# Scattering gate-scaled expert rows by addition onto the residual rows in memory, in place of stored result rows and gated sums

### What does this kernel compute?

```python
def hier_moe(h, w_rg, b_rg, w_re, b_re, w_eg, w_eu, w_ed):
    ...
    gates = p_grp * (top_p / jnp.sum(top_p, axis=-1, keepdims=True))
    eid = g_sel * EXPERTS_PER_GROUP + top_i
    ...
    def expert(args):
        xblk, e = args
        return (jax.nn.silu(xblk @ w_eg[e]) * (xblk @ w_eu[e])) @ w_ed[e]

    yb = lax.map(expert, (xb, block_e)).reshape(slots, D)
    y = jnp.zeros((N + 1, D), jnp.float32).at[buf_tok].add(yb.astype(jnp.float32) * buf_gate[:, None])
    return y[:N].astype(h.dtype)

def trunk_layer(...):
    ...
    x = x + jnp.concatenate([y_pool, y_conv], axis=-1) @ w_out + b_out
    hm = rms_norm(x, norm2_g).reshape(B * T, D)
    x = x + hier_moe(hm, w_rg, b_rg, w_re, b_re, w_eg, w_eu, w_ed).reshape(B, T, D)
```

### What does the change do?

The rows of y2 and the sums over them are gone. The gates are computed in the first pair of the loop, before the first results, and 18 matmuls of 128x128 by 128x48 spread them over the slots of all 48 blocks into a table. ScalarE multiplies by the slot's gate as it evicts the result, and GpSimd's scatter adds (`compute_op=ALU.add`) onto the rows of x2. x2 has 128 rows more, one for each lane, and an empty slot of lane p goes to row T + p with a gate of zero; so all 128 lanes of a block are scattered, where empty ones were left out before. A scatter waits until the one before it, of the other buffer, has landed. In the tail, x2 is loaded after the last scatter, one tile at a time, and squared at once. The router's one-hot tables also change: the row number is now a factor of the block table and no longer of the lane table, and both choices of a token have the same row number.

```diff
-        y2_dram = nc.dram_tensor("y2_scratch", [2 * T, D], F32).ap()
+
+        x2_dram = nc.dram_tensor("x2_scratch", [T + P, D], F32).ap()
...
+        hot_gate = ye[1][:, 0:2 * NT * NBLK].rearrange("p (s b) -> p s b", b=NBLK)
...
+                if t == 0:
+                    sp.wait_ge(gb_in, 32)
+                    sp.dma_start(x2_dram[T:T + P, :], bo_bc).then_inc(past_out, 16)
...
-            for s in range(2):
-                sp.wait_ge(x2_out[s], 16 * len(range(s, NT, 2)))
-            for t in (4, 5, 6, 7, 8, 0, 1, 2, 3):
-                if t % 2 == 0:
-                    sp.wait_ge(low_done, over(n_pairs - 1, (NP - 2 if t // 2 in LAST else RAWS) + t // 2))
-                sp.dma_start(x_in[t][0:ROWS[t], :], x2_dram[t * P:t * P + ROWS[t], :]).then_inc(f_x[t], 16)
+            sp.wait_ge(low_done, over(n_pairs - 1, NP - 1))
             sp.dma_start(gf_bc, norm_f_g.partition_broadcast(P)).then_inc(gf_in, 16)
-
-            def load_y2(t):
-                r = ROWS[t]
-                sp.dma_start(y_in[t % FB][0:r, :], y2_dram[2 * t * P:2 * (t * P + r), :]
-                             .rearrange("(p k) n -> p (k n)", k=2)).then_inc(f_in[t % FB], 16)
-
             sp.wait_ge(scat[0], 16 * n_pairs + 16)
             sp.wait_ge(scat[1], 16 * n_pairs + 16)
-            for t in range(FB):
-                load_y2(t)
             for t in range(NT):
-                if t + FB < NT:
-                    sp.wait_ge(f_acc, 2 * t + 2)
-                    load_y2(t + FB)
+                sp.dma_start(x_in[t][0:ROWS[t], :], x2_dram[t * P:t * P + ROWS[t], :]).then_inc(f_x[t], 16)
+            for t in range(NT):
...
+                act.wait_ge(gate_set, 2 * j + b + 1)
+                act.activation(ye[b], ye_ps, ACT.Copy, scale=gcur[:, b:b + 1]).then_inc(ye_done, 1)
...
-                act.wait_ge(f_acc, 2 * t + 2)
+                act.wait_ge(f_x[t], 16)
...
+                    for s in range(2 * NT):
+                        pe.matmul(gate_ps_tab, hots[s].bitcast(F32), hot_gate[:, s, :], start=(s == 0),
+                                  stop=(s == 2 * NT - 1))
                     slot_table("over", 0, 2 * NT)
...
-                dve.tensor_tensor(hot_own[:, a:b, :], iota[:, 0:E].unsqueeze(1).to_broadcast([P, 2, E]),
-                                  s_b[:, a:b].unsqueeze(2).to_broadcast([P, 2, E]), ALU.is_equal)
                 for s in (a, b - 1):
-                    ins = dve.tensor_scalar(hots[s], iota[:, :], lane[:, s:s + 1], tokv[:, s:s + 1], ALU.is_equal,
-                                            ALU.mult)
+                    dve.tensor_scalar(hot_own[:, s, :], iota[:, 0:E], s_b[:, s:s + 1], tokv[:, s:s + 1], ALU.is_equal,
+                                      ALU.mult)
+                for s in (a, b - 1):
+                    ins = dve.tensor_scalar(hots[s], iota[:, :], lane[:, s:s + 1], None, ALU.is_equal)
...
+            step(dve.tensor_scalar(past[:, :], tokv[:, 0:1], float(T), None, ALU.add))
...
-                step(dve.tensor_scalar(idx_f[:, 1, a:b], ix_ps[:, a:b], 0.0, FAR, ALU.is_equal, ALU.mult))
+                step(dve.tensor_scalar(idx_f[:, 1, a:b], ix_ps[:, a:b], 0.0, past[:, :], ALU.is_equal, ALU.mult))
                 step(dve.scalar_tensor_tensor(idx_f[:, 0, a:b], ix_ps[:, a:b], -1.0, idx_f[:, 1, a:b], ALU.add, ALU.add))
-                step(dve.tensor_copy(s_idx[:, 1 + a:1 + b], idx_f[:, 0, a:b]))
-                dve.tensor_scalar(g_idx[:, a:b], s_idx[:, 1 + a:1 + b], 1, None, ALU.logical_shift_right).then_inc(idx_done, 1)
+                dve.tensor_copy(idx[:, a:b], idx_f[:, 0, a:b]).then_inc(idx_done, 1)
+
+            def gates_own():
+
+                dve.wait_ge(past_out, 16)
+                dve.wait_ge(scat[1], 16)
+                dve.wait_ge(exp_done, 2)
+                step(dve.tensor_reduce(gtmp[:, 0, :], gdif[:, :, :], AX_X, ALU.add))
+                step(dve.tensor_scalar(gtmp[:, 1, :], edif[:, :], 1.0, None, ALU.add))
+                step(dve.tensor_tensor(gtmp[:, 0, :], gtmp[:, 0, :], gtmp[:, 1, :], ALU.mult))
+                step(dve.reciprocal(gates[:, :, 0], gtmp[:, 0, :]))
+                step(dve.tensor_tensor(gates[:, :, 1], gates[:, :, 0], edif[:, :], ALU.mult))
+                step(dve.tensor_tensor(s_b, gates_s, s_o, ALU.mult))
+                step(dve.tensor_tensor(s_b, gates_s, s_b, ALU.subtract))
+                dve.tensor_tensor(hot_gate[:, :, 0:E], Mx, s_b.unsqueeze(2).to_broadcast([P, 2 * NT, E]), ALU.mult)
...
+                over = hot_gate[:, :, E:NBLK]
+                step(dve.tensor_tensor(over, iota[:, E:NBLK].unsqueeze(1).to_broadcast([P, 2 * NT, OVERFLOW]),
+                                       s_b.unsqueeze(2).to_broadcast([P, 2 * NT, OVERFLOW]), ALU.is_equal))
+                step(dve.tensor_tensor(hot_over, over, tokv[:, :].unsqueeze(2).to_broadcast([P, 2 * NT, OVERFLOW]),
+                                       ALU.mult))
+                dve.tensor_tensor(over, over, gates_s.unsqueeze(2).to_broadcast([P, 2 * NT, OVERFLOW]),
+                                  ALU.mult).then_inc(hot_done, 1)
...
+                    gates_own()
...
+                    dve.tensor_copy(gate_tab[:, 0:NBLK], gate_ps_tab).then_inc(gate_done, 1)
...
-            def combine(t):
-                r, s = ROWS[t], t % FB
-                dve.wait_ge(f_x[t], 16)
-                dve.wait_ge(f_in[s], 16 * (t // FB + 1))
-                for k in range(2):
-                    dve.scalar_tensor_tensor(x_in[t][0:r, :], y_in[s][0:r, k * D:(k + 1) * D], gates[0:r, k, t:t + 1],
-                                             x_in[t][0:r, :], ALU.mult, ALU.add).then_inc(f_acc, 1)
-                    dve.wait_ge(f_acc, 2 * t + k + 1)
...
             def scatter(b, at):
-                pool.indirect_dma_start(out=y2_dram,
+                pool.indirect_dma_start(out=x2_dram,
                                         out_offset=bass.IndirectOffsetOnAxis(ap=at, axis=0),
+                                        in_=ye[b], in_offset=None, bounds_check=last_row, oob_is_err=True,
+                                        compute_op=ALU.add).then_inc(scat[b], 16)
+
+            pool.wait_ge(past_out, 16)
+            for b in range(2):
+                pool.indirect_dma_start(out=x2_dram,
+                                        out_offset=bass.IndirectOffsetOnAxis(ap=idx[:, NBLK:NBLK + 1], axis=0),
                                         in_=ye[b], in_offset=None,
                                         bounds_check=last_row, oob_is_err=False).then_inc(scat[b], 16)
...
             def store_rows(j, b, count=None):
                 pool.wait_ge(ye_done, 2 * j + 3 + b)
                 pool.wait_ge(scat[b], 16 * (j + 1))
-                pool.wait_ge(idx_done, 2)
-                pool.tensor_copy(cur[:, 2 + b:3 + b], s_idx[:, bass.ds(2 * j + 1 + b, 1)]).then_inc(cur_done, 1)
+
+                pool.wait_ge(scat[1 - b], 16 * (j + 1 + b))
+                pool.tensor_copy(gcur[:, b:b + 1], gate_tab[:, bass.ds(2 * j + 2 + b, 1)]).then_inc(gate_set, 1)
+                pool.tensor_copy(cur[:, 2 + b:3 + b], idx[:, bass.ds(2 * j + b, 1)]).then_inc(cur_done, 1)
                 pool.wait_ge(cur_done, 4 * j + (count or (6, 8)[b]))
                 pool.sem_inc(cur_seen, 1)
                 scatter(b, cur[:, 2 + b:3 + b])
...
+                    pool.wait_ge(gate_done, 1)
+                    for b in range(2):
+                        pool.tensor_copy(gcur[:, b:b + 1], gate_tab[:, b:b + 1]).then_inc(gate_set, 1)
```

More of the change, by code:

```diff
@@ L93, in trunk_kernel @@
         hm_dram = nc.dram_tensor("hm_scratch", [T, D], F32).ap()
-        x2_dram = nc.dram_tensor("x2_scratch", [T, D], F32).ap()
-        y2_dram = nc.dram_tensor("y2_scratch", [2 * T, D], F32).ap()
+        x2_dram = nc.dram_tensor("x2_scratch", [T + P, D], F32).ap()
         big = sb("big", [P, 2 * KD * T], F32R)
@@ L172, in trunk_kernel @@
         prod = r_s2[:, 0:2 * NT * E].rearrange("p (s e) -> p s e", e=E)
-        assert 2 * T < 4096 and NT == KD + 1 and 2 * KD * (T - D) >= KD * P and SEQ == KD * P
+        assert T < 4096 and NT == KD + 1 and 2 * KD * (T - D) >= KD * P and SEQ == KD * P
         hots = ([big[:, 2 * KD * D + i * P:2 * KD * D + (i + 1) * P] for i in range(KD)] +
@@ L191, in trunk_kernel @@
         ye = [g2_bc, bo_bc]
+        hot_gate = ye[1][:, 0:2 * NT * NBLK].rearrange("p (s b) -> p s b", b=NBLK)
         assert D + 2 * NT * E + FF <= SZ_S2 and (RAWS + 4) * HP <= SZ_V + SZ_U + SZ_H + SZ_W + SZ_S1 + SZ_T + D - 2 * E
-        FB = 6
         x_in = [arena[:, t * D:(t + 1) * D] for t in range(NT)]
         gf_bc = arena[:, NT * D:(NT + 1) * D]
-        y_in = [arena[:, (NT + 1 + 2 * s) * D:(NT + 3 + 2 * s) * D] for s in range(FB)]
-        junk_f = arena[:, (NT + 1 + 2 * FB) * D:(NT + 2 + 2 * FB) * D]
+        junk_f = arena[:, (NT + 1) * D:(NT + 2) * D]
         ident = sb("ident", [P, P])
@@ L230, in trunk_kernel @@
         edif = sb("edif", [P, NT])
-        gates = sb("gates", [P, 2, NT])
```

(46 more changed lines are left out.)

### What does the profiler show before the change?

The page is one execution under the profiler, slowest core; times in us unless marked ns, Lnnn a source line. Parts: engine busy times, 40 slices in busy tenths (PEclk is TensorE's granted clock), DMA queues, the critical chain, the costliest instruction groups (busy, mean ns, idle before and its releaser), DMA issues.

```text
span 1030.8 us, 13764 instructions
## 1 busy us (share of the span) xinstructions
PE 929.1 (90%) x4582; PEld 787.4 (76%) x4582; DVE 838.2 (81%) x940; ACT 590.7 (57%) x559; POOL 162.6 (16%) x205
## 2 busy tenths in 40 slices
PE   4999999998999964899999999999999999999900
PEld 3999987866888763688888888888888888888700
DVE  5488997377578686898998989898989989898658
ACT  7311101256432233678887878777878788787423
POOL 2000000000000021231222222222212222222100
PEclk8999999999999956999999999999999999999955
DMA  9411242213332254899999999999999999999876
GB/s 272 137 42 41 64 131 59 81 41 125 123 142 103 93 183 142 324 387 390 392 382 399 376 407 391 401 385 388 391 389 382 386 385 376 401 375 390 288 295 239
DMA packets 70953, 275.68 MB, mean 267 GB/s; under 512 B 16799, under 2 KB 31647, under 8 KB 45257
## 3 DMA queue, kind: packets, MB, share of 16 engines
q1 hardware_dynamic: 61129, 257.41, 66.5%
q0 software_dynamic: 9792, 17.85, 4.5%
HBM read 259.33 MB, written 31.38 MB: 282 GB/s over the span
## 4 chain that ended last, share of the span: by engine, by line
PE 85%; DVE 6%; DMA 3%; issue 2%; ACT 2%; SPq 1%; POOLq 0%; DVEq 0%; POOL 0%; ACTq 0%
PE ps L1121 11%; PE ps L1123 11%; PE ps L1122 11%; PE ps L1138 6%; PE ps L1140 6%; PE ps L1139 6%; PE ps L881 4%; PE ps L882 4%; PE ps L883 4%; PE ps L925 3%; PE ps L1034 3%; PE ps L1035 3%; PE ps L1036 3%; PE ps L1107 3%; DVE arena L1669 2%
## 5 line engine op out<-in xcount | busy, mean ns | idle before, releaser
L1581 DVE TENSOR_TENSOR big<-arena,big 128x2048 fp32r<-128x2048 f32 x128 | 287.2, 2285 | 0.0
L779 ACT ACTIVATE big<-arena 128x2048 fp32r<-128x2048 f32 x128 | 243.2, 1915 | 14.7 <-DMA arena<-in_w_eg 12.0
L1121 PE MATMUL ps<-big,ring 128*128 128x512 f32 x512 | 203.3, 397 | 3.6 <-DVE ring L1586 2.4
L1123 PE MATMUL ps<-big,ring 128*128 128x512 f32 x512 | 200.1, 391 | 0.0
L1122 PE MATMUL ps<-big,ring 128*128 128x512 f32 x512 | 199.8, 390 | 0.0
L1581 DVE TENSOR_TENSOR slot_tail<-arena,slot_tail 128x2048 fp32r<-128x2048 f32 x62 | 139.1, 2286 | 0.0
L779 ACT ACTIVATE slot_tail<-arena 128x2048 fp32r<-128x2048 f32 x62 | 117.2, 1920 | 5.2 <-DVE eob L1566 3.1
L1121 PEld LDWEIGHTS ps<-big,ring 128*128 128x128 f32 x512 | 96.6, 189 | 23.3 <-DVE ring L1586 2.8
L1123 PEld LDWEIGHTS ps<-big,ring 128*128 128x128 f32 x512 | 96.5, 188 | 20.6
L1122 PEld LDWEIGHTS ps<-big,ring 128*128 128x128 f32 x512 | 96.7, 189 | 19.0
L1138 PE MATMUL ps<-slot_tail,hTr 128*128 128x512 f32 x248 | 99.2, 400 | 0.0
(11 more groups left out here) (241 smaller groups left out, 1410.4 us busy)
## 6 DMA issues: line engine op xcount, KB each, us to landing
arena<-in_w_eg SPq DMA_DIRECT2D x64, 1024.0 KB, 8.8
arena<-in_w_eu SPq DMA_DIRECT2D x64, 1024.0 KB, 10.3
arena<-in_w_ed SPq DMA_DIRECT2D x64, 1024.0 KB, 10.4
arena<-in_x_prompt SPq DMA_DIRECT2D x16, 512.0 KB, 5.0
arena<-y_scratch SPq DMA_DIRECT2D x8, 1024.0 KB, 11.3
arena<-in_w_in SPq DMA_DIRECT2D x12, 512.0 KB, 4.5
arena<-in_conv_band SPq DMA_DIRECT2D x8, 576.0 KB, 4.5
arena<-in_w_out SPq DMA_DIRECT2D x8, 512.0 KB, 4.6
```

The lines of the kernel that those rows point to most:

```text
L779: act.activation(we_h[n % SLOTS], raw[n % RAWS], ACT.Copy).then_inc(high_done, 1)
L1121: pe.matmul(out, part_h[b][:, k, :], wh[:, i, :], start=(k == 0), stop=False)
L1123: ins = pe.matmul(out, part_l[b][:, k, :], wh[:, i, :], start=False, stop=(k == KD - 1))
L1581: dve.tensor_tensor(we_l[n % SLOTS], raw[n % RAWS], we_h[n % SLOTS].bitcast(F32), ALU.subtract).then_inc(low_done, 1)
```

### How fast was the old version?

| | |
|---|---|
| median of 3 runs | 1036.37 us (1031.96 to 1038.74) |
| the profiled execution | 1032.55 us, its span 1030.8 us |
| TensorE busy | 929.1 us, 90% of the span |
| VectorE busy | 838.2 us, 81% |
| ScalarE busy | 590.7 us, 57% |
| GpSimd busy | 162.6 us, 16% |
| moved by DMA | 275.68 MB, mean 267 GB/s |
| HBM | 259.33 MB read, 31.38 MB written |

### What was expected?

It took the end to be set by the tail, where TensorE has nothing to do, and the experts' loop, with TensorE always busy and DMA nearly full: 1036 - 17 + 4 + 5 = 1028 us, range 1012 to 1066.

### Faster or slower?

Slower: a run takes 1.1% more time than it did.

The changed kernel takes 1047.36 us (median of 4, 1046.42 to 1048.49), against 1036.97 us before on the same chip: a ratio of 1.0114, with a 95% interval of 1.0087 to 1.0141. It is slower, by 10.4 us in the medians. The profiled executions have spans of 1045.9 and 1030.8 us, 15.1 us apart: that of before took 1032.55 us, 4.4 us under its median, and that of after 1047.95 us, 0.6 us over its own.

A forecast was written before the change was run, and what follows sets the result against it.

The forecast's parts named there:

- The tail: After the last scatter: without VectorE's gated passes ScalarE sets the pace, last store at about 1010, not 1027; about 17 us less.
- the loop's room for DMA: Experts' loop: about 1.5 MB more per pair, 11%; part fits beside busy TensorE, the rest costs about 5 us over sixteen pairs.
- The strongest counter-case: Loop: slow scatters or no DMA room add 2 to 3 us per pair, ending near 1065 us; slower by over 1% 0.30.
- Its other half: Loop: adding twice the rows takes a scatter's landing from 10.1 to 18 us or more, past the 17.8 us between scatters.
- The first pair: Before the slot table: eighteen matmuls of 48 columns and some ten small VectorE steps make it about 4 us longer.

### Why was the prediction wrong?

The forecast was 1028 us: 17 us off the tail, 4 us more in the first pair, 5 us more in the loop. Measured were 1047.4 us, against 1037.0 us before: 1.1% slower where 0.8% faster was forecast. The main cause is that the scatter adds: with the scatter as a plain write of the same rows, and all the rest of the change kept, the kernel took 1021.4 us. The parts below are read from two profiled executions whose spans are 15.1 us apart, where the medians are 10.4 us apart.

**The tail was right.** It said that the two gated passes of VectorE go, that ScalarE's square and root set the pace at about 1.5 us for each tile, and that 17 us come off. From the last eviction to the end it was 50.3 us and is 33.5 us, 16.8 us less. ScalarE takes 1.37 us per tile (the second square starts at 1027.30 and the ninth at 1036.86, 9.56 us for seven tiles). The last scatter lands in 6.2 us and not 3.2, but the first tile starts only 1.8 us later after the scatter's issue than the first sum did, where 2 us were allowed. That the total came out so close is in part luck: up to the last scaling 19.4 us are gone, and the last stores, whose time the prediction left as it was, end 5.8 us after it and not 3.4.

**The step that failed is the loop's room for DMA.** The prediction counted bytes, written and read, and got 11% more DMA work for each pair of experts. It then guessed that part of this would fit beside the matmuls, and that sixteen pairs would pay 5 us. They paid 21.6 us, and 1.6 us more between the last gather and the last eviction. In time, the queue of the gathers and scatters went from 3.0 to 6.9 us for each pair of 35.4 us, which is 11% as well. That this agrees is in part luck, as a third of the counted bytes was the writing of the empty slots' rows, and written plainly those rows cost nothing in the end: 1021.4 us with them and 1021.4 us without. The profile of before had a DMA share of 0.98, which speaks against the guess, and ScalarE's rounding of the weights was already idle for pieces that had not landed, though only for 6.1 us from 614 to 970 us. The kernel went from bound by TensorE at 35.39 us a pair to one in which ScalarE waits for weights, at 37.46 us.

**The main cause is the addition in the scatter.** With the scatter as a plain write of the same 128 rows, the kernel took 1021.4 us, 26 us less, up to 3 us of them in the tail, and all pairs from the second on took 35.39 us. A plain row of 4096 bytes is a packet of 159 ns in the trace and an added row one of 327 ns, 2.06 times as long. The Trainium skill, on its page "Collectives: The Full Stack" (section "The bandwidth ceiling: the fold count and why AG ≠ RS ≠ AR"), says of a ReduceScatter, whose sums are made in the DMA engines, that it is slower than an AllGather because each sum needs two source reads and not because the add costs cycles. The factor of two here agrees, but no run here parts the read from the arithmetic, and the profile's 250.42 MB read from HBM are the same with additions and without. That these packets do harm through the weight stream is shown by the run in which only three quarters of the weight bytes were loaded: with all additions in place the pairs went back to 35.39 us, and the one run took 1020.1 us in all.

**The strongest counter-case had the right mechanism.** It said that if DMA had no room for the 11%, each pair would grow by 2 to 3 us and the kernel end near 1065 us; slower by over 1% had a chance of 0.30. The pairs grew by 2.0 to 2.1 us, but only from the sixth pair on, as the loop first used up what it had loaded ahead. Its other half, that the scatters' landing time would hold up the next scatter, did not happen: they land in 10.6 us (10.1 before), at most 13.8, and GpSimd's waits are for the eviction.

**The first pair was put at 4 us and cost 6.7 us.** The 18 gate matmuls do take 4.1 us on the path (411.87 to 415.98). Left out was TensorE's clock: in the changed kernel it was granted 0.83 from 415 to 425 us and 0.50, which is 1.2 GHz, from 430 to 435 us; in the kernel before it was 1.00 from 410 us on. Moved into a gap of 3.3 us in which TensorE waited for VectorE, the same matmuls cost nothing that can be seen: the clock stayed at 1.00, the second pair started 8.3 us sooner, and the kernel took 1040.7 us, 6.7 us less. The Trainium skill's page "TensorE: Matmul & The Clock Gate" (section "Part 1: The HAM clock gate (the "warmup" mystery)") says that the array's clock follows how busy TensorE has just been. The granted clock of 0.50 after the gap and of 1.00 with the gap filled agree with it, but the gap is not enough by itself: the kernel before has one as long, 3.33 us, with 1.00 behind it. How much of the 8.3 us beyond the 4.1 of the matmuls is the clock was not measured apart. The traces differ by 2.0 us more ahead of the first gather (390.0 and 392.1 us), but this is within what kernels with the same instructions up to there show, 387.5 to 392.1 us.

**What stays open** is how the additions' cost depends on their number, and so by what rule they hold the weights up. It isn't proportional to their DMA time. With the empty slots dropped, 68 rows of each block were added and not 128, the software queue's time fell from 6.9 to 4.6 us per pair, and the kernel took 1053.3 us, longer than with all 128 (1047.4 us). With the 68 rows spread over all lanes it took 1045.3 us, so which lanes hold them is worth 8 us. With 34 rows added it took 1033.0 us, at 3.1 us of the queue's time per pair, while plain rows of 4.0 us a pair cost nothing. In all kernels that drop rows, with additions or without, the weight stream itself took 32.0 to 32.5 us of DMA time per pair, and 31.2 to 31.5 in those that scatter all 128 beside whole weight pieces; why, no run shows.

### What carries over to other kernels?

An addition in a scatter is not a free sum. It moves the work from an engine pass in the tail to the DMA engines, at twice the time of a plain row, and whether that pays depends on what the DMA does while the scatters run. Where a stream of weights fills it to a share of 0.98 beside matmuls that never wait, count on no room for additions: here 1.0 us more of plain rows for each pair fitted, and even 34 added rows of each block, at about the queue time of the plain rows before (3.1 and 3.0 us), made the pairs 1.1 us longer. Expect the cost as a longer loop, late, once the pieces loaded ahead are used up: measured over the first four pairs it would not have been seen. Before putting small matmuls on a path with gaps in it, look for a gap: here they cost nothing in one, and the granted clock stayed at 1.00.

### What did the runs show of the hardware beyond the expected?

- A scatter's row of 4096 bytes is one packet: 159 ns written plainly, 327 ns added. The profile counts the same bytes for both, in the queue and in HBM, so the cost of additions shows in the packets' time alone.
- A dropped row still makes a packet of 4 to 8 bytes (of the software queue's 9792 packets in each kernel, 5440 have 8 bytes or less with the empty slots dropped, and 3520 without). The landing time hardly changes: 10.5 us with about 68 rows of a block added, 10.6 us with 128.
- The share of the DMA engines doesn't tell what room is left: with plain writes of 128 rows, all of it was used (89.1% and 11.3%) and ScalarE waited for no weight piece, and with 34 added rows the sum of both queues was the same, 35.6 us against 35.5 us per pair, but the pair was 36.48 us and not 35.39.
